# Attention scores that contract over all 128 rows, with zeros in the other head's rows

### What is the reference?

```python
def memory_attention(q_mem, mem, w_mem_kv):          # both layers, 4 heads of 64
    k, v = jnp.split(mem @ w_mem_kv, 2, axis=-1)
    ...
    s = jnp.einsum('bthd,bmhd->bhtm', q, k).astype(jnp.float32) * (MEM_HEAD_DIM ** -0.5)
    ...

def nsa_mix(x, w_in, kc, vc, ks, vs, kw_pad, vw_pad, slopes):   # layer 1, 12 heads of 64 in 2 groups
    ...
    s_s = jnp.einsum('bghqd,bgqkld->bghqkl', qb, k_sel) * scale - m[..., None] * dist_s
    ...
    s_w = jnp.einsum('bghqd,bgkd->bghqk', qb, kw) * scale - m * dist_w
```

### Which lines change?

The shared keys and the memory keys each become two tensors: number r holds the keys in rows 64r to 64r+63 and zeros in the other 64 rows. A score takes all 128 rows of the queries and the key tensor of its head's half. The second shared tensor lies over the last four heads of the first attention's keys, the second memory tensor in free space. DVE clears the zero rows, the shared ones once, the memory ones in each attention; ACT copies the memory keys in two instructions of 64 rows.

```diff
-        shared_k = a.take(2, GROUPS, T)
-        ksel, kwin = shared_k[:, 0, :, :], shared_k[:, 1, :, :]
+        shared_k = [a.take(2, GROUPS, T)]
...
+        shared_k.append(kh[:, HEADS - 4:HEADS, :].rearrange("p (j g) t -> p j g t", g=GROUPS))
...
-        k_mem = a.take(2, T)
+        k_mem = [a.take(2, T)]
...
+        k_mem.append(a.take(2, T))
...
             elif kind == "mem":
                 half = HD * (i % 2)
-                         scores=[(q_mem[half:half + HD, i // 2, r * P:(r + 1) * P], k_mem[half:half + HD, i // 2, :])
+                         scores=[(q_mem[:, i // 2, r * P:(r + 1) * P], k_mem[i % 2][:, i // 2, :])
...
                 g, half = i // HPG, HD * (i % 2)
-                keys = shared_k[half:half + HD, :, g, 0:w]
+                keys = shared_k[i % 2][:, :, g, 0:w]
-                         scores=[(qh[half:half + HD, i // 2, cols], keys)],
+                         scores=[(qh[:, i // 2, cols], keys)],
...
             def mem_keys(m):
                 act.wait_ge(piece_done, piece_base(f"mem{m}") + 1)
-                run(k_mem[:, :, :], Y[1][:, :], ACT.Copy).then_inc(S("mem_ready"), 1)
+                for r in range(2):
+                    rows = slice(r * HD, (r + 1) * HD)
+                    last = run(k_mem[r][rows, :, :], Y[1][rows, :].rearrange("p (a t) -> p a t", t=T), ACT.Copy)
+                last.then_inc(S("mem_ready"), 1)
...
                 V.tensor_copy(kh[r, :, :], wide(rope_t[r, 2, :], HEADS)).then_inc(S("rope_key_ready"), 1)
+                clear_mem_keys()
...
             def shared():
                 q0 = piece_base("nsa_kv")
+                for r in range(2):
+                    V.memset(shared_k[r][(1 - r) * HD:(2 - r) * HD, :, :, :], 0.0)
...
-                for j, dst in enumerate((ksel, kwin)):
+                for j in range(2):
                     for g in range(GROUPS):
                         src = B[1][g * HD:(g + 1) * HD, j * T:(j + 1) * T]
                         for r in range(2):
-                            V.tensor_copy(dst[r * HD:(r + 1) * HD, g, :], src).then_inc(S("shared_v"), 1)
+                            V.tensor_copy(shared_k[r][r * HD:(r + 1) * HD, j, g, :], src).then_inc(S("shared_v"), 1)
+
+            def clear_mem_keys():
+                for r in range(2):
+                    V.memset(k_mem[r][(1 - r) * HD:(2 - r) * HD, :, :], 0.0)
 
             def nsa():
+                clear_mem_keys()
```

### What does the profiler show before the change?

How to read it: one execution, slowest core, us unless ns; L and a number is a source line. 1 busy time by engine, 2 the same in 40 slices (tenths; PEclk the granted TensorE clock), 3 DMA queues, 4 the chain that set the end, 5 groups by cost and what they waited for, 6 DMA issues and landing times.

```text
span 3107.6 us, 52364 instructions
## 1 busy us (share of the span) xinstructions
PE 3009.4 (97%) x18414; PEld 2668.5 (86%) x18414; DVE 2322.3 (75%) x4339; ACT 1529.4 (49%) x2659; POOL 114.8 (4%) x132
## 2 busy tenths in 40 slices
PE   8998999999999998899999999999999999999998
PEld 7876887888578897799999988887789999988887
DVE  7856897786576787689899955555579989965555
ACT  5435543543454464555544444544645544445544
POOL 0010121001010000000000000000100000000000
PEclk9999999999999999999999999999999999999999
DMA  8762776876135542145544455555335544455554
GB/s 323 287 260 82 256 299 238 295 286 223 55 122 190 177 166 105 45 167 189 183 144 142 141 182 194 191 195 192 133 136 183 187 154 141 141 176 193 192 195 150
DMA packets 124976, 567.82 MB, mean 183 GB/s; under 512 B 13872, under 2 KB 14000, under 8 KB 97328
## 3 DMA queue, kind: packets, MB, share of 16 engines
q1 hardware_dynamic: 108864, 504.41, 46.7%
q0 software_dynamic: 15264, 58.73, 5.5%
q10 hardware_dynamic: 720, 3.00, 0.2%
HBM read 565.03 MB, written 1.05 MB: 182 GB/s over the span
## 4 chain that ended last, share of the span: by engine, by line
PE 86%; DVE 5%; ACT 2%; issue 1%; DMA 0%; DVEq 0%; ACTq 0%
PE turn L359 46%; PE gather L359 39%; ACT arena L1365 1%; PE turn L872 0%; DVE arena L2616 0%; ACT hT L1365 0%; ACT L1365 0%; DVE arena L2307 0%; DVE arena L2475 0%; DVE arena L2302 0%; DVE ring_low L2156 0%; PE gather L667 0%; DVE ring_low L2149 0%; DVE arena L2063 0%; DVE arena L2424 0%
## 5 line engine op out<-in xcount | busy, mean ns | idle before, releaser
L1365 ACT ACTIVATE dense<-ring 128x1024 fp32r<-128x1024 f32 x544 | 575.9, 1059 | 385.3 <-PE gather L359 347.8
L2638 DVE TENSOR_TENSOR ring_low<-ring,dense 128x1024 fp32r<-128x1024 f32 x544 | 662.4, 1219 | 67.8 <-ACT dense L1365 64.8
L359 PE MATMUL turn<-expert_src_high,ring_low 128*128 128x256 f32 x2496 | 698.8, 280 | 0.0
L359 PE MATMUL turn<-expert_src_high,dense 128*128 128x256 f32 x2304 | 657.8, 286 | 1.0 <-DVE expert_src_low L2140 1.0
L359 PE MATMUL turn<-expert_src_low,dense 128*128 128x256 f32 x2304 | 645.7, 280 | 0.0
L359 PE MATMUL gather<-dense 128*128 128x512 f32 x2048 | 631.6, 389 | 2.1 <-DVE ring_low L2638 2.1
L359 PE MATMUL turn<-rounded 128*128 128x512 f32 x1408 | 494.0, 392 | 0.0
L359 PEld LDWEIGHTS turn<-expert_src_high,ring_low 128*128 128x128 f32 x2496 | 471.8, 189 | 0.0
L359 PEld LDWEIGHTS gather<-dense 128*128 128x128 f32 x2048 | 384.5, 188 | 82.7 <-DVE ring_low L2638 2.9
L359 PEld LDWEIGHTS turn<-expert_src_high,dense 128*128 128x128 f32 x2304 | 435.4, 189 | 1.7 <-issue 1.7
L359 PEld LDWEIGHTS turn<-expert_src_low,dense 128*128 128x128 f32 x2304 | 435.5, 189 | 0.0
(11 more groups left out here) (259 smaller groups left out, 3888.3 us busy)
## 6 DMA issues: line engine op xcount, KB each, us to landing
ring<-tiles_in SPq DMA_DIRECT2D x544, 512.0 KB, 3.3
ring<-stream SPq DMA_DIRECT2D x205, 1024.0 KB, 5.5
arena<-ada_in POOLq DMA_DIRECT2D x96, 512.0 KB, 4.6
arena<-tables_in POOLq DMA_DIRECT2D x6, 1024.0 KB, 7.1
arena<-keys_in SPq DMA_DIRECT2D x2, 1024.0 KB, 7.8
arena<-c_in POOLq DMA_DIRECT2D x3, 512.0 KB, 5.5
hT<-x_in SPq DMA_DIRECT2D x1, 1024.0 KB, 5.3
x_rows<-rows_in ACTq DMA_DIRECT2D x1, 1024.0 KB, 21.3
```

The costliest lines, as they stand in the source:

```text
L359: return nc.tensor.matmul(out, lhsT, rhs, start=start, stop=stop, skip_group_check=True)
L1365: return nc.scalar.activation(out, in_, func, **kw)
L2638: V.tensor_tensor(tile_words(t, ring_low).bitcast(R32), tile_words(t), tile_high[:, t % AHEAD, :], ALU.subtract).then_inc(S("tile_low"), 1)
```

### How long did it take before?

| what | value |
|---|---|
| time of the profiled execution, its span | 3109.25 us, 3107.6 us |
| TensorE busy over the span | 3009.4 us, 97% |
| DVE, ACT busy over the span | 75%, 49% |
| first attention, 265 to 300 us: TensorE busy, granted clock | 27.46 us of 35, 1.00 |
| second attention, 778 to 794 us: the same | 15.27 us of 16, 1.00 |
| second attention, 794 to 811 us: the same | 14.51 us of 17, 0.70 |
| second attention, 811 to 872 us: the same | 60.75 us of 61, 1.00 |
| the same stretch: DVE, ACT busy | 43.30 us, 35.58 us |

### What did the forecast say?

The prediction took TensorE to set the pace in the second attention, with room on DVE and ACT. 3106.6 - 3.75 - 0.7 + 0.55 = 3102.7 us, leaned down 0.7 us for the clock to 3102.0 us; range 3095 to 3107.

### Faster or slower?

Run time stayed within half a per cent, down by 0.17%.

With the change the kernel takes 3101.72 us (median of 20 runs, 3096.91 to 3104.47); the kernel before, timed beside it, takes 3105.83 us (3102.85 to 3121.52). The ratio of the runs is 0.9983, 95% interval 0.9977 to 0.999 (the two medians alone give 0.9987): faster by 4.1 us in the median.

A forecast was written before the change was run, and what follows sets the result against it.

The forecast's parts named there:

- The step between tile shapes: Second attention: 128-row scores let the transposes' weights load during the score, saving 0.15 us for a unit.
- Its sum: Second attention: 3.75 us saved over some 25 of 28 units, plus an estimated 0.7 us at seven 128-row fillings.
- The second ACT copy of the memory keys: Second attention: two ACT instructions replace one of 0.57 us in a queue TensorE waits on, costing 0.55 us.
- The clock: Near 794 to 811 us: a fuller array may shorten the half-speed stretch of some 10 us; lean 0.7 us down.
- The memsets: DVE's zeroing falls into its waits ahead of projections, the long one at 522 us before 5.76 us idling: nothing.
- The case that the prediction named as the strongest against itself: Doubled copy's wait adds ten half-clock microseconds, costing 5 us; shape steps return nothing: about 3112 us; slower overall given 0.08.

### Why was the prediction right, and where two of its terms were wrong?

The main cause of the measured 4.1 us is the shape of the scores. With everything of the change kept and only the scores taken over 64 rows again, the kernel took 3106.21 us, the time of before. With 128 rows the second attention was 3.75 us shorter (88.29 for 92.04 us) with the same 3.4 us at half clock and the same two copies of the memory keys.

- *The step between tile shapes (from the start of one group of matmuls to the next where their shape changes), counted as 0.15 us for a unit.* The mechanism was right: the transposes follow a score of the same columns after 0.97 us where it was 1.06 us, because their weights are loaded while the score runs (at 790.51 us, the transposes starting at 790.94 us), and with 64 rows only when they start. The Trainium skill, page "TensorEngine Tiling (Array Packing)", section "Key Properties", says that a change of the tiling mode drains TensorE. The trace is in line with it: with 64 rows the step is 0.09 us longer behind a score and 0.06 us longer behind its transposes. The Trainium skill, page "TensorE: Matmul & The Clock Gate", section "The mechanism", says that weight loads overlap running matmuls only where the row group differs, and also that TensorE pulls a load ahead that goes to the background weight buffer. Here the load at 790.51 us overlaps a score over the same 128 rows, so the first of these two statements does not hold by itself, and the measurement decides.
- *Its sum, 3.75 us for 25 units and 0.7 us for the fillings (pieces of the memory's projection between the scores).* The shape brought 3.75 us for both together, so the equal figure for the units alone is a coincidence. In the steady part half of the step was not paid out: a pair of units went from 4.81 to 4.66 us, not to 4.51 us, because the round of a score over DVE (bias, maximum) and ACT (exponent, copy) back to TensorE became the limit and TensorE waits 0.14 us (0.45 for 0.31 us) in each pair. The prediction took room on DVE and ACT by busy time for room in the round of waits. Ahead of the first product with the values another 0.68 us of the gain went into waiting for ACT (2.56 us of idling for 1.88 us with 64 rows and the same copies). The steps around a filling brought more than the 0.1 us counted for each: from the start of a filling of ten instructions to the next score 2.15 for 2.36 us, and from a score of two instructions over 256 columns to its filling 0.43 for 0.62 us.
- *The second ACT copy of the memory keys, counted as 0.55 us.* As a wait the term was nearly right, 0.74 us for 0.55: a copy of half the partitions does take as long as one of all (0.57 and 0.57 us), ACT's next instruction comes 0.73 us later, and the idling of TensorE grows by 0.74 us, with 64-row scores (1.14 to 1.88) as with 128-row ones (1.82 to 2.56). What it left out is what the wait does to the clock. With 64-row scores, which have a half-clock stretch with either copy, the second copy cost 0.5 us in the median (3106.21 us for 3105.69 us before, ratio 0.9996, interval 0.9987 to 1.0006). With 128-row scores it cost more: on one chip the change for the shared keys alone, with one copy, took 3097.99 us and the whole change 3102.82 us; on another chip the whole change with the second half of the copy on DVE took 3098.35 us, and the change for the shared keys with a split copy 3102.70 us. One difference (4.8 us) holds the copy less the gain of the memory's own scores, 0.48 us, the other (4.35 us) the copy and that gain, so by medians the copy costs between 3.9 and 5.3 us; by means the two differences are 2.1 and 3.1 us. The traces place 2.4 us of that in the second attention (86.33 to 88.75 us; 85.85 to 88.29 us): the 0.74 us of idling and 3.4 us at half clock right behind it, which cost half of their length, 1.7 us. The rest lies outside the attention and is not fully placed: in the layer norm behind it, at about 895 us, every execution with the second copy had 6.8 us at half clock and every one without it 3.4 us; why was not tried. Over the whole program the profiled executions with 128-row scores had 60.7 and 61.5 us at half clock with one copy and 71.8 to 81.3 us with two, but part of the difference lies ahead of the second attention, and single executions can't say how much of it is the copy's.
- *That cost is not paid by every run alike.* With 128-row scores and one copy, 15 of 22 times lie below 3099.5 us, six between 3101.9 and 3102.7 us and one at 3117.96 us; with two copies, 4 of 44 lie below 3099.5 us. The 4 to 5 us between the medians are thus about the distance between two groups of times, and the second copy changes which group is the usual one. What sets the groups apart was not shown: the two profiled executions with one copy (3097.29 and 3097.37 us) are both of the lower one.
- *The clock, a lean of 0.7 us down.* The change as a whole did not shorten the half-clock stretch by an amount that can be called its own: it was 6.8 and 3.4 us in two executions, and 10.2 and 3.4 us before. With one copy on ACT, the 128-row scores were free of it in both executions looked at.
- *The memsets, counted as nothing.* The run with the DVE copy has them all and is as fast as the run without those for the memory.

The sum came out 0.3 us from the measured time (a change of 4.6 us was forecast, 4.1 us measured), and that closeness is partly luck. In executions with the same 3.4 us at half clock the second attention took 91.29 us before, 92.04 us with the second copy added and 88.29 us with the 128-row scores as well: 0.75 us lost and 3.75 us won, 3.0 us in all, where the sum had 0.55 and 4.45 us, and a lean of 0.7 us on the clock that no run shows. What the sum left out altogether is that the two act together: with one ACT copy the 128-row scores take the kernel 7.7 us (shared keys alone) and 9.6 us (all, half of the copy on DVE) below the kernel before timed beside them, and the second copy takes back about half of that.

The case that the prediction named as the strongest against itself, some 3112 us, was that the longer wait brings ten more microseconds at half clock and the shape steps pay nothing because the switch to the 64-column tiles of the products stays. With 128-row scores the longer wait does bring time at half clock that one copy did not have; but it is 3.4 to 6.8 us, not ten, and the shape steps do pay although the switch to the 64-column tiles stays.

### What carries over to other kernels?

Where a matmul over half the rows stands between matmuls over all of them, zeros in the other rows cost no columns and let the next weights load while it runs; look in the trace whether the weight load starts ahead of its matmuls or with them. Price an added instruction on a helper engine by the wait that it sits in, and by what that wait does to TensorE's clock, not by its own length: one more ACT copy of 0.59 us cost 0.5 us beside the 64-row scores and some 4 to 5 us in the median beside the 128-row ones. And when TensorE gets faster in a pipelined stage, follow the chain once round the other engines before counting the gain per step in full.

### What did the runs show of the hardware?

- TensorE fell from full speed (2.4 GHz) to half (1.2 GHz) at two waits on ACT that stand close together, in most executions at or just behind the second; in the first execution of the change it fell at the first (the four products at 795.41 us took 1.12 us, elsewhere 0.65 or 0.66 us). With 64-row scores this happened after idling of 1.14 and 1.35 us (both executions of the kernel before) and 1.88 and 1.35 us; with 128-row scores it did not happen after 1.82 and 1.35 us (one execution) and 1.81 and 1.34 us (another), and did after 2.56 us (three executions). Whether the live rows, the order of the instructions ahead of the wait or the moment at which it comes decides that was not tried and stays open.
- The lengths at half clock there were 0, 3.4, 6.8 and 10.2 us; the same kernel had 10.2 us in one execution and 3.4 us in another. One profile's clock is therefore no property of a kernel.
- An ACT copy out of PSUM of 64 partitions by 512 took 0.57 to 0.59 us, one of 128 partitions by 512 took 0.57 us. Two of 64 partitions kept ACT's next instruction 0.73 us longer than one of 128 (1.20 for 0.47 us from the copy's start).
